# A decoder trunk's first microseconds: which loads are waited for, and in what order the first normalized input and weights are split

**Profile.** The page is one execution under the profiler, slowest core; times in us unless marked ns, Lnnn a source line. Parts: engine busy times, 40 slices in busy tenths (PEclk is TensorE's granted clock), DMA queues, the critical chain, the costliest instruction groups (busy, mean ns, idle before and its releaser), DMA issues.

```text
span 1199.1 us, 18784 instructions
## 1 busy us (share of the span) xinstructions
PE 1175.2 (98%) x5900; PEld 989.9 (83%) x5900; DVE 966.1 (81%) x1077; ACT 832.5 (69%) x937; POOL 67.9 (6%) x110
## 2 busy tenths in 40 slices
PE   7999999999998999999999999999999999999997
PEld 7997788887897778888888888888888888888885
DVE  5776655555757579999999999999999989989997
ACT  5434544444637578788788888878878878878885
POOL 1000000000000042001002001001001001000000
PEclk9999999999999999999999999999999999999999
DMA  7672665569350199999999999999999999999980
GB/s 227 207 270 71 211 197 187 176 197 328 105 211 1 44 399 397 389 390 383 389 390 375 389 392 359 389 393 359 390 390 363 395 386 357 394 387 360 395 302 36
DMA packets 185689, 359.18 MB, mean 300 GB/s; under 512 B 12021, under 2 KB 71477, under 8 KB 185653
## 3 DMA queue, kind: packets, MB, share of 16 engines
q1 hardware_dynamic: 182832, 348.99, 80.3%
q0 software_dynamic: 2016, 7.34, 2.3%
q10 hardware_dynamic: 804, 2.39, 0.5%
HBM read 351.86 MB, written 6.82 MB: 299 GB/s over the span
## 4 chain that ended last, share of the span: by engine, by line
PE 94%; DVE 2%; ACT 2%; issue 1%; DMA 0%; ACTq 0%; DVEq 0%
PE ps L1245 30%; PE ps L1247 30%; PE ps L1246 30%; PE ps L1351 1%; PE ps L1357 1%; DVE wlo L811 1%; PE ps L1322 1%; ACT whi L522 1%; PE ps L1620 1%; DMA raw<-in_a_conv_w 0%; PE ps L1521 0%; PE ps L1577 0%; ACT hT_hi L536 0%; DVE hTf L836 0%; PE ps L1504 0%
## 5 line engine op out<-in xcount | busy, mean ns | idle before, releaser
L811 DVE TENSOR_TENSOR wlo<-raw,whi 128x1024 fp32r<-128x1024 f32 x658 | 784.9, 1223 | 154.7 <-ACT whi L522 136.6
L522 ACT ACTIVATE whi<-raw 128x1024 fp32r<-128x1024 f32 x658 | 687.2, 1059 | 246.6 <-PE ps L1247 242.6
L1245 PE MATMUL ps<-whi,hT_hi 128*128 128x512 f32 x912 | 361.7, 397 | 1.7 <-DVE hT_lo L1183 0.9
L1247 PE MATMUL ps<-whi,hT_lo 128*128 128x512 f32 x912 | 356.2, 391 | 0.0
L1246 PE MATMUL ps<-wlo,hT_hi 128*128 128x512 f32 x912 | 355.9, 390 | 0.0
L1247 PEld LDWEIGHTS ps<-whi,hT_lo 128*128 128x128 f32 x912 | 171.6, 188 | 36.7
L1245 PEld LDWEIGHTS ps<-whi,hT_hi 128*128 128x128 f32 x912 | 171.6, 188 | 36.4 <-issue 1.8
L1246 PEld LDWEIGHTS ps<-wlo,hT_hi 128*128 128x128 f32 x912 | 171.9, 189 | 34.0
L1245 PE MATMUL ps<-whi,actT_hi 128*128 128x512 f32 x440 | 172.4, 392 | 0.0
L1247 PE MATMUL ps<-whi,actT_lo 128*128 128x512 f32 x440 | 171.7, 390 | 0.0
L1246 PE MATMUL ps<-wlo,actT_hi 128*128 128x512 f32 x440 | 171.3, 389 | 0.0
(11 more groups left out here) (228 smaller groups left out, 824.4 us busy)
## 6 DMA issues: line engine op xcount, KB each, us to landing
raw<-in_moe_w_gu SPq DMA_DIRECT2D x352, 512.0 KB, 8.1
raw<-in_moe_w_down SPq DMA_DIRECT2D x176, 512.0 KB, 8.1
raw<-in_ffn_w_gu SPq DMA_DIRECT2D x44, 512.0 KB, 4.8
raw<-in_a_w_in SPq DMA_DIRECT2D x24, 512.0 KB, 4.5
raw<-in_ffn_w_down SPq DMA_DIRECT2D x22, 512.0 KB, 3.8
raw<-in_w_kv SPq DMA_DIRECT2D x16, 512.0 KB, 8.8
raw<-in_a_w_out SPq DMA_DIRECT2D x8, 512.0 KB, 8.7
raw<-in_b_w_q SPq DMA_DIRECT2D x8, 512.0 KB, 4.0
```

What stands on the lines that cost most here:

```text
L522: act.activation(whi[:, ring(at)], slot(s)[:, h * HALF:(h + 1) * HALF], ACT.Copy).then_inc(hi_done, 1)
L811: dve.tensor_tensor(wlo[:, ring(at)], slot(s)[:, h * HALF:(h + 1) * HALF], whi[:, ring(at)], ALU.subtract).then_inc(lo_done, 1)
L1245: pe.matmul(to, left[0], right[0], start=first, stop=False, skip_group_check=True)
L1247: return pe.matmul(to, left[1], right[0], start=False, stop=last, skip_group_check=True)
```

**Old kernel.**

- median of the runs: 1200.39 us
- profiled execution, its own time: 1200.87 us
- its span: 1199.1 us
- granted TensorE clock, mean: 0.996
- TensorE busy: 1175.2 us (98%)
- VectorE busy: 966.1 us (81%)
- ScalarE busy: 832.5 us (69%)
- memory traffic: 359.18 MB, mean 300 GB/s
- chain that ended last, share of TensorE: 94%

**Reference program.**

```python
def rms_norm(x, g):
    y = x * lax.rsqrt(jnp.mean(x * x, axis=-1, keepdims=True) + RMS_EPS)
    return y * g

def short_conv_mixer(h, w_in, conv_w, w_out):
    c_gate, val, b_gate = jnp.split(h @ w_in, 3, axis=-1)      # w_in 1024 x 3072
    u = c_gate * val
    conv = causal_depthwise_width3(u, conv_w)
    return (b_gate * conv) @ w_out

# x: (1, 256, 1024) float32
# layer 0:  x += short_conv_mixer(rms_norm(x, g_mix[0]), w_in, conv_w, w_out)
#           x += swiglu(rms_norm(x, g_ffn[0]), ffn_w_gu, ffn_w_down)
# shared K, V from rms_norm(x, g_kv)
# layer 1:  x += stick_breaking_attention(rms_norm(x, g_mix[1]) @ w_q, K, V) @ w_o
#           x += moe_swiglu(rms_norm(x, g_ffn[1]), ...)        # top 2 of 8 experts
# output:   rms_norm(x, g_final)
```

**Modification.** The vectors are loaded as before by four transfers, but g_mix goes to a place and a semaphore of its own and is transposed alone; the other 48 rows are transposed behind the first unit's products. The two halves of x and the two of the first weight unit are issued in turns. The first high parts are written by ScalarE straight from the transposed x in PSUM, four activations of 128 x 128 for each quarter with the gain as scale; VectorE forms the low parts by a fused multiply and subtract from the same PSUM. The first weight half is split between the first two quarters. The squares, the root, its inverse and the diagonal tiles move behind the split of unit 1, and the product that spreads the roots moves behind unit 1's products.

```diff
--- before.py
+++ after.py
@@ -77,7 +77,7 @@
 
 def landed(u):
 
-    return 32 * (sum(1 for v in range(u + 1) if slot_of(v) == slot_of(u)))
+    return 32 * (sum(1 for v in range(u + 1) if slot_of(v) == slot_of(u))) - (16 if slot_of(u) == slot_of(U_WIN) else 0)
 
 
 def prev_on_slot(u):
@@ -213,7 +213,8 @@
         conv_u = raw[:, 9 * UNIT + 512:9 * UNIT + 512 + 2 * 258].rearrange("p (c n) -> p c n", c=2)
         conv_a = raw[:, 10 * UNIT:10 * UNIT + 512].rearrange("p (c n) -> p c n", c=2)
         conv_b = raw[:, 10 * UNIT + 512:10 * UNIT + 1024].rearrange("p (c n) -> p c n", c=2)
-        vrows = raw[0:64, 8 * UNIT:8 * UNIT + P]
+        mix_rows = raw[0:16, 8 * UNIT:8 * UNIT + P]
+        vrows = raw[0:48, 8 * UNIT + P:8 * UNIT + 2 * P]
         ATT = 7 * UNIT
         lpart = [raw[:, ATT + 768 * b:ATT + 768 * (1 + b)].rearrange("p (h n) -> p h n", h=2) for b in range(2)]
         wpart = [raw[:, ATT + 768 * (2 + b):ATT + 768 * (3 + b)].rearrange("p (h n) -> p h n", h=2) for b in range(2)]
@@ -260,6 +261,7 @@
         half_used = sem("half_used")
 
         x_half_in = [sem("x_half_in0"), sem("x_half_in1")]
+        win_first_in, mix_in = sem("win_first_in"), sem("mix_in")
         vec_in, rw_in, gr_in, gf_in, out_s = (
             sem("vec_in"), sem("rw_in"), sem("gr_in"), sem("gf_in"), sem("out_s"))
         ident_done, const_done = sem("ident_done"), sem("const_done")
@@ -346,7 +348,9 @@
                 sp.dma_start(x[:, :, 512 * h:512 * h + 512],
                              x_in[0].rearrange("(t p) n -> p t n", p=P)[:, :, 512 * h:512 * h + 512]).then_inc(
                     x_half_in[h], 16)
-            for c in range(3):
+                sp.dma_start(slot(0)[:, h * HALF:(h + 1) * HALF].rearrange("p (k n) -> p k n", k=4),
+                             cols_src(w_in[0], 0)[:, 4 * h:4 * h + 4, :]).then_inc((win_first_in, raw_in[0])[h], 16)
+            for c in range(1, 3):
                 load(U_WIN + c, cols_src(w_in[0], c * D))
             with sp.Fori(0, 3) as r:
                 for c in range(3):
@@ -532,7 +536,7 @@
 
             def h_quarter(n, q, reg=0, to=hT_hi):
 
-                act.wait_ge(hm_done, lin(reg, 2, n + 1))
+                act.wait_ge(hm_done, lin(reg, 2, n - 3))
                 act.activation(to[:, q // 2, 4 * (q % 2):4 * (q % 2) + 4, :],
                                hTf[:, n % 2, :].rearrange("p (k n) -> p k n", k=4), ACT.Copy).then_inc(hh_done, 1)
 
@@ -558,21 +562,37 @@
                                ACT.Copy).then_inc(ch_done, 1)
 
 
+            act.dma_start(mix_rows, g_mix.rearrange("a (k p) -> (a k) p", p=P)).then_inc(mix_in, 16)
             row = 0
-            for src in (g_mix.rearrange("a (k p) -> (a k) p", p=P), g_ffn.rearrange("a (k p) -> (a k) p", p=P),
+            for src in (g_ffn.rearrange("a (k p) -> (a k) p", p=P),
                         g_kv.rearrange("(k p) -> k p", p=P), conv_w[0].rearrange("a (k p) -> (a k) p", p=P)):
                 n = src.shape[0]
-                act.dma_start(raw[row:row + n, 8 * UNIT:8 * UNIT + P], src).then_inc(vec_in, 16)
+                act.dma_start(raw[row:row + n, 8 * UNIT + P:8 * UNIT + 2 * P], src).then_inc(vec_in, 16)
                 row += n
+
+            def first_high(n):
+
+                q = FIRST_QUARTERS[n]
+                act.wait_ge(tr_done, n + 1)
+                for k in range(4):
+                    kt = 4 * (q % 2) + k
+                    last = act.activation(hT_hi[:, q // 2, kt, :], ps[:, q, P * k:P * (k + 1)], ACT.Copy,
+                                          scale=vecT[:, kt:kt + 1])
+                last.then_inc(hh_done, 1)
+
+            act.wait_ge(vecT_done, 1)
             for h in range(2):
                 for n in (2 * h, 2 * h + 1):
-                    h_quarter(n, FIRST_QUARTERS[n])
-                split(U_WIN, halves=(h,))
+                    first_high(n)
+                    if n == 0:
+                        act.wait_ge(win_first_in, 16)
+                        act.activation(whi[:, ring(0)], slot(0)[:, 0:HALF], ACT.Copy).then_inc(hi_done, 1)
+            split(U_WIN, halves=(1,))
+            split(U_WIN + 1)
             act.wait_ge(const_done, 1)
             for t in range(TT):
                 square(0, t, two(xq[:, t]))
             deviation(0)
-            split(U_WIN + 1)
             split(U_WIN + 2)
             with act.Fori(0, 3) as r:
                 split(U_WIN + 3, r, 3, 1)
@@ -922,24 +942,37 @@
                                   ALU.subtract).then_inc(cl_done, 1)
 
 
+            def first_low(n):
+
+                q = FIRST_QUARTERS[n]
+                dve.wait_ge(hh_done, n + 1)
+                for k in range(4):
+                    kt = 4 * (q % 2) + k
+                    last = dve.scalar_tensor_tensor(hT_lo[:, q // 2, kt, :], ps[:, q, P * k:P * (k + 1)],
+                                                    vecT[:, kt:kt + 1], hT_hi[:, q // 2, kt, :], ALU.mult,
+                                                    ALU.subtract)
+                last.then_inc(ht_done, 1)
+
             dve.wait_ge(vecT_ps, 1)
-            dve.tensor_copy(vecT[:, :], ps[:, 7, 0:64]).then_inc(vecT_done, 1)
+            dve.tensor_copy(vecT[:, 0:16], ps[:, 7, 0:16]).then_inc(vecT_done, 1)
             dve.wait_ge(vecT_done, 1)
-            for h in range(2):
-                for n in (2 * h, 2 * h + 1):
-                    q = FIRST_QUARTERS[n]
-                    scale_quarter(n, q, "mix0", q, tr=n)
-                for n in (2 * h, 2 * h + 1):
-                    low_quarter(n, FIRST_QUARTERS[n])
-                split(U_WIN, halves=(h,))
+            first_low(0)
+            split(U_WIN, halves=(0,))
+            first_low(1)
+            first_low(2)
+            first_low(3)
+            split(U_WIN, halves=(1,))
+            split(U_WIN + 1)
             dve.wait_ge(const_done, 1)
             inverse(0)
             diagonals(0)
-            split(U_WIN + 1)
+            split(U_WIN + 2)
+            dve.wait_ge(vecT_ps, 2)
+            dve.tensor_copy(vecT[:, 16:64], ps[:, 7, 16:64]).then_inc(vecT_done, 1)
             rows(1)
             dve.tensor_tensor(rrow2[:, :], rrow[:, :], rrow[:, :], ALU.mult)
+            dve.wait_ge(vecT_done, 2)
             dve.drain()
-            split(U_WIN + 2)
             with dve.Fori(0, 3) as r:
                 split(U_WIN + 3, r, 3)
                 conv(0, r)
@@ -1371,8 +1404,8 @@
 
             pe.wait_ge(ident_done, 1)
             keep_warm(6)
-            pe.wait_ge(vec_in, 64)
-            pe.transpose(ps[:, 7, 0:64], vrows, ident[0:64, 0:64]).then_inc(vecT_ps, 1)
+            pe.wait_ge(mix_in, 16)
+            pe.transpose(ps[:, 7, 0:16], mix_rows, ident[0:16, 0:16]).then_inc(vecT_ps, 1)
 
             for n, q in enumerate(FIRST_QUARTERS):
                 if n % 2 == 0:
@@ -1387,11 +1420,14 @@
                     pe.wait_ge(c_copied, r)
                 to_cols(U_WIN, 4, r, 3, fresh=first)
                 if first:
-                    pe.wait_ge(const_done, 1)
-                    spread_rstd(1)
+                    pe.wait_ge(vec_in, 48)
+                    pe.transpose(ps[:, 7, 16:64], vrows, ident[0:48, 0:48]).then_inc(vecT_ps, 1)
                 else:
                     pe.wait_ge(conv_done, r)
                 to_cols(U_WIN + 1, 5, r, 3)
+                if first:
+                    pe.wait_ge(const_done, 1)
+                    spread_rstd(1)
                 to_cols(U_WIN + 2, 6, r, 3)
 
             win_step(0, True)
@@ -1474,7 +1510,7 @@
                         transposes(2, 1)
             k_rows(U_V + 3, 6, h_left, TT, range(4, 8), (False, True))
 
-            pe.wait_ge(hm_done, 16)
+            pe.wait_ge(hm_done, 12)
             for k in range(4):
                 if k >= 2:
                     pe.wait_ge(kq_copied, k - 1)
```

**Estimate beforehand.** The prediction took TensorE to wait for inputs at the beginning and to be busy throughout behind it. Gains of 2.0 + 0.7 + 1.95 - 0.6 = 4.0 us gave 1196.3 us, range 1194.6 to 1198.3.

**After the run.** Run time stayed within half a per cent, down by 0.22%.

The changed kernel took 1197.70 us (median of 20 runs, 1196.94 to 1198.49), the one before in the same runs 1200.47 us. The ratio is 0.9978, with a 95% interval of 0.9972 to 0.9984: 2.8 us less. The profiled execution took 1197.89 us, and its span is 1196.1 us against 1199.1 us.

The account below looks back on a forecast made before the run.

Parts of the forecast that it names:

- Nothing is bound by throughput at the beginning: Kernel's beginning: TensorE waits for inputs, later is busy throughout; a gain there passes on unless a later stage takes it.
- The load: Start: g_mix issued first, wait ends with x's first half at 5.5 to 6.5 us, not 7.90; gain 2.0 us.
- Unit 0's two halves: First weight unit: without hTf's two buffers the halves start 3.4 us apart instead of 4.08; gain 0.7 us.
- Unit 1 behind it: Unit 1, split ahead of the squares, follows after 2.9 us, not 4.85: gain 1.95, spreading product takes back about 0.6.
- The convolution's slack: First convolution round, ended some 3 us before TensorE's need: slack goes to about nothing, nothing subtracted, gain less certain.
- the prediction's way to a slower kernel: x's second half third, small activations, idle VectorE push first convolution 3 us past TensorE's need: 1201.5 us; chance slower 0.02.

**Why the prediction was right in its direction and 1.4 us off in its size.**

**The main cause.** The change made the kernel 2.8 us faster, 1197.70 us against 1200.47, because two things that the start needs are no longer waited for together with things that it doesn't need: g_mix with the other small vectors (transposed at 4.47 instead of 7.90 us), and the first half of the first weight unit with the second. With only the wait for all the vectors put back, the changed kernel took 1200.65 us beside 1200.25 us of the kernel before: the whole gain was gone. The kernel before with only these two parts took 1197.41 us beside 1200.54, a gain of 3.1 us. With g_mix alone it gained 1.4 us, since ScalarE then waited until 9.77 us for the whole weight unit. The rest of the change (x and the first weight unit loaded in turns, high parts straight from PSUM, later squares) gives, taken together, no more than it costs. The high parts from PSUM were not tried by themselves.

The first stage is the work on `w_in`. Each line gives the starts of its first and its last product in one profiled execution, and the median gain over the kernel before in the same series (its interval is about 1.1 us to either side, 0.7 for the changed kernel):

| kernel | first product, us | last product, us | gain, us |
|---|---|---|---|
| before | 13.81 | 86.08 | |
| before, only g_mix waited for | 12.16 | 84.42 | 1.4 |
| the same, and only the first weight half | 10.91 | 83.09 | 3.1 |
| changed | 12.45 | 83.07 | 2.8 |
| changed, waits for all small vectors | 15.54 | 86.04 | -0.4 |
| changed, waits for the whole weight unit | 13.43 | 83.92 | 2.0 |
| changed, squares ahead of unit 1 | 12.50 | 83.41 | 2.5 |
| changed, both halves of x loaded first | 12.00 | 83.52 | 2.6 |
| changed, ScalarE's table loaded early | 12.40 | 83.26 | 2.6 |
| changed, both of these (the fastest of its runs was profiled) | 11.74 | 82.24 | 2.5 |

The prediction was 1196.3 us with a range of 1194.6 to 1198.3, which holds the measured time, 1.4 us above the forecast; it expected a gain of 4.0 us where 2.8 were measured. That is 0.22% less time, just past the 0.2% on which it had put a chance of 0.85, and the interval (0.16 to 0.28%) has room on both sides of it. Its steps, one by one:

- **"Nothing is bound by throughput at the beginning, and a lead gained there passes to the end."** This held. The lead at the last product of the first stage was as large as at the end of the span, 3.0 us.
- **The load: the first product was to come 2.0 us earlier, because the wait for small vectors would end with x's first half, and the steps behind it would take the same 5.9 us as before.** This step failed. The first half of x was there at 5.2 us, even earlier than assumed, yet the first weight product moved from 13.81 to 12.45 us, by 1.36. The steps took 7.2 us. One reason is the order of the loads: x's second half came third and landed at 8.22 us, and TensorE's queue has its eight transposes and twelve filling passes ahead of the first product. These ran at 0.21 us each; the same twelve passes took 2.77 us here and 1.50 us with both halves of x loaded first. A second limit lay just below. ScalarE's table load had moved behind the wait for the first transposed quarter (6.43 us instead of 2.76), and the low parts that the first product needs were ready only at about 12.3 us (four steps of 0.27 us from 11.16 us on, an estimate from the row). So lifting one limit moved the first product little: to 12.40 us with the table loaded early, and to 12.00 us with x loaded first.
- **What the load's term left out.** It spoke of g_mix only. With g_mix alone the kernel gained 1.4 us; without the first weight half's own semaphore, which had no term in the sum, the changed kernel lost 0.8 us. That the sum came near in spite of this is in part luck.
- **Unit 0's two halves, 0.7 us.** The distance of their starts went from 4.08 to 3.33 us, a gain of 0.75. The size is partly luck: the 24 products of the half need 2.9 us at 0.12 us each, the second half starts without a wait, and the other 0.45 us is the slow pace of the first four (12.45 to 13.39 us).
- **Unit 1 behind it, 1.95 us less 0.6 for the spreading product.** Unit 1 started 3.15 us behind the second half where it had needed 4.85: 1.7 us. But this term was booked as the new order's own, and it isn't: with the squares put back ahead of unit 1, unit 1 starts only 1.16 us later and the spreading product is done in that wait. At the last product of the stage 0.34 us of this is left, and the median gain is 2.5 us instead of 2.8.
- **The convolution's slack, nothing subtracted.** The slack did go to nothing, and a little beyond: TensorE waited near 37 us, a hole of 0.40 us where 0.12 us is the pace, so 0.28 us should have been in the sum. It did not go 3 us beyond, as the prediction's way to a slower kernel had it.

The leads add up to 1.36 + 0.75 + 1.70 = 3.81 us at unit 1. Of this 0.8 us is lost again, mainly by the spreading product behind unit 1 (24.78 to 25.15 us, 0.37) and the hole (0.28), which leaves the 3.0 us of the spans.

What stays open is why the same kernel varies from run to run. With both halves of x loaded first the runs spread over 3 us (1196.52 to 1199.78 us), and the mean granted clock of the two slowest is 0.994 where the fastest has 0.999; but only one execution of each kernel was profiled.

**What to carry to other kernels.**

When the first wait of a kernel is shortened, list every arrival that the first product needs, with its landing time: here g_mix was transposed at 4.47 us and the first half of x at 5.2; with the weights behind x, the first weight half came at 8.5 and the whole unit at 9.8 us; with the loads in turns, x's second half came at 8.2 us. Splitting the semaphore of one of them gains up to the next in the list and no further, so split them together. An engine's queue counts as an arrival too: work placed ahead of the first product, be it transposes of data that come late or filling passes, holds it even when its inputs are there.

Where a piece of work is moved out of one wait, look at what else used that wait. Moving the squares and the spreading product behind unit 1 let unit 1 start 1.16 us earlier, but the spreading product then cost time of its own and the convolution's slack was gone; 0.34 us of it was left at the end of the stage.

**What the runs showed of the hardware.**

- **TensorE's clock after a wait.** With both halves of x loaded ahead of the weights, TensorE idled 2.81 us ahead of its first weight product. The granted clock of 12 to 14 us was 0.50, the 1.2 GHz level, and products started 0.21 us apart instead of 0.12. With g_mix alone the wait was 3.17 us and the clock 0.50 as well. With both halves of x first and ScalarE's table loaded early, the wait was 2.22 us and the products kept 0.12 us. These are one execution each. With x first alone the earlier start behind a longer wait was worth nothing: the first product came at 12.00 us instead of 12.45, and the last product of the stage 0.45 us later. The Trainium skill, "TensorE: Matmul & The Clock Gate", in the section "What's actually happening", says that the gate has only two states, half and full rate. The rows fit: 0.50 in the stretch that the slow products fill, and 0.91 and 0.78 in the stretches just before and behind it, read here as means over both states.
- **The granted clock can miss a slow stretch.** In the changed kernel the first products start at 12.80, 13.02 and 13.23 us, 0.21 apart, just as at clock 0.50, and so were the twelve filling passes ahead of them (2.77 us from 10.03 us on), while the clock of the stretch is given as 1.00:

```profile
12.00:14.00 2.00, 2.00 (x14) 2.00 (x14) 2.00 (x9) 2.00 (x6) 0.00 (x0) 1.00 1.11 351
```

- **Where ScalarE's table load runs.** In the kernel before, the first activation had one wait, and the load of its table ran at 2.76 us. In the changed kernel two waits stand ahead of it, and the load ran at 6.43 us, behind the first quarter's transposes. One activation of 128 x 1 ahead of these waits brought it back to 2.79 us. That it is the second wait that holds the load is read from the order in the code; no run changed the number of waits alone. The load takes 1.28 us in every trace; the Trainium skill, "ScalarE: Activation LUTs", in "What ACT_TABLE_LOAD costs", gives about 1283 ns for the load itself, and the trace agrees.
- **Small pieces from PSUM.** Four activations of 128 x 128 from PSUM, with the gain as scale, took 1.14 us where one of 128 x 512 from SBUF took 0.63 us, and VectorE's four fused low parts took 1.13 us where one pass had taken 0.69. Together that is 0.95 us more for a quarter, and the gain's own pass, which the direct way saves, took 0.7 us. No run changed this part alone.
